# Moving three gate row quarters from ahead of the levels into levels 1 to 3 of the second chunk's recursion

## The edit

The three last quarters of the gate's second half and second token tile are no longer issued between the start value (`X0`) and the levels. One of them is issued between the first and the second products of each of the levels 1 to 3 (`v` = 0, 1, 2). Nothing else is changed.

```diff
                     full(blocks(b, 0, lambda i, ps: w_XX[ps, g, 1, i, :], lambda i, ps: cst("ident64")[ps, :]),
                          ("X0", l, tt, g))
-                if tt:
-                    gate_rows(l, 1, 1, (1, 2, 3))
                 for v in range(LEVELS - 1):
                     for g in range(2):
...
                         value_rows(l, v - 3)
+                    if tt and v < 3:
+                        gate_rows(l, 1, 1, (v + 1,))
                     for g in range(2):
```

## What the kernel has to compute

```python
gate_logits = h @ wl[:, c3:]
def step(state, inp):
    r_t, w_t, k_t, v_t, a_t, b_t = inp
    sa = jnp.einsum('bhij,bhj->bhi', state, a_t)
    state = (state * w_t[:, :, None, :] + sa[..., None] * b_t[:, :, None, :]
             + v_t[..., None] * k_t[:, :, None, :])
    return state, jnp.einsum('bhij,bhj->bhi', state, r_t)
...
gate = jax.nn.sigmoid(gate_logits[..., i * D_MODEL:(i + 1) * D_MODEL])
term = gate * (y_b @ w_branch[layer, i])
merged = term if merged is None else merged + term
...
x = x + merged @ w_out[layer]
```

## The kernel as it stood

| | |
|---|---|
| three runs, median | 2036.34 us (2035.37 to 2040.27) |
| profiled execution, its own time | 2041.21 us |
| its span | 2039.4 us |
| TensorE matmul busy | 1932.7 us (95%) |
| VectorE busy | 1602.3 us (79%) |
| ScalarE busy | 1225.4 us (60%) |
| mean granted TensorE clock | 0.976 of full speed |

### One profiled run, no edit

How to read it: one execution, slowest core, us unless ns; L and a number is a source line. 1 busy time by engine, 2 the same in 40 slices (tenths; PEclk the granted TensorE clock), 3 DMA queues, 4 the chain that set the end, 5 groups by cost and what they waited for, 6 DMA issues and landing times.

```text
span 2039.4 us, 32968 instructions
## 1 busy us (share of the span) xinstructions
PE 1932.7 (95%) x12612; PEld 1645.6 (81%) x12612; DVE 1602.3 (79%) x1928; ACT 1225.4 (60%) x1448; POOL 37.6 (2%) x58
## 2 busy tenths in 40 slices
PE   7998989899999998899799999999999999999996
PEld 7986878699989887787688787887878878788785
DVE  5768566565548787656499998999989999899996
ACT  5545244444446452244377787777877778787774
POOL 0000000000000010000000000000000000000000
PEclk9999989999989999989799999999999999999998
DMA  7443017355444431145199998999989999899992
GB/s 252 144 166 120 29 49 260 124 197 176 145 153 136 156 126 60 44 170 201 50 367 361 338 371 308 374 358 340 370 310 371 351 345 379 304 370 350 345 372 106
DMA packets 212856, 486.80 MB, mean 239 GB/s; under 512 B 10544, under 2 KB 14768, under 8 KB 212560
## 3 DMA queue, kind: packets, MB, share of 16 engines
q1 hardware_dynamic: 207952, 481.14, 65.1%
q10 hardware_dynamic: 4736, 3.40, 0.6%
HBM read 483.46 MB, written 1.05 MB: 238 GB/s over the span
## 4 chain that ended last, share of the span: by engine, by line
PE 78%; DVE 11%; issue 5%; ACT 4%; POOL 1%; DMA 0%; DVEq 0%; SPq 0%; ACTq 0%; POOLq 0%
PE bank L1321 9%; PE bank L1323 9%; PE bank L1322 9%; PE bank L1314 4%; PE bank L1316 4%; PE bank L1315 4%; PE bank L623 2%; PE bank L941 2%; PE bank L624 2%; PE bank L625 2%; PE bank L1200 2%; PE bank L1203 2%; PE bank L1202 2%; DVE split L2472 2%; PE bank L1252 2%
## 5 line engine op out<-in xcount | busy, mean ns | idle before, releaser
L2472 DVE TENSOR_TENSOR split<-slab,split 128x1024 fp32r<-128x1024 f32 x672 | 799.2, 1220 | 48.5 <-ACT split L1808 28.5
L1808 ACT CAST split<-slab 128x1024 fp32r<-128x1024 f32 x672 | 696.9, 1050 | 153.5 <-PE bank L1323 94.0
L1321 PE MATMUL bank<-split 128*128 128x512 f32 x896 | 356.6, 398 | 13.2 <-DVE split L2472 13.2
L1323 PE MATMUL bank<-split 128*128 128x512 f32 x896 | 350.7, 391 | 0.0
L1322 PE MATMUL bank<-split 128*128 128x512 f32 x896 | 349.5, 390 | 0.0
L2161 DVE TENSOR_TENSOR split<-slab,split 128x1024 fp32r<-128x1024 f32 x122 | 148.3, 1223 | 129.8 <-ACT split L1689 128.9
L1689 ACT CAST split<-slab 128x1024 fp32r<-128x1024 f32 x122 | 126.9, 1048 | 162.9 <-PE bank L1203 61.1
L1321 PEld LDWEIGHTS bank<-split 128*128 128x128 f32 x896 | 168.7, 188 | 51.2 <-DVE split L2472 17.6
L1323 PEld LDWEIGHTS bank<-split 128*128 128x128 f32 x896 | 168.5, 188 | 36.7
L1322 PEld LDWEIGHTS bank<-split 128*128 128x128 f32 x896 | 168.9, 188 | 33.3
L1500 ACT CAST slab_r<-slab 128x1024 fp32r<-128x1024 f32 x116 | 120.6, 1052 | 114.3 <-PE bank L612 69.8
(11 more groups left out here) (349 smaller groups left out, 3177.9 us busy)
## 6 DMA issues: line engine op xcount, KB each, us to landing
slab<-in_moe_wg SPq DMA_DIRECT2D x112, 1024.0 KB, 7.2
slab<-in_moe_wu SPq DMA_DIRECT2D x112, 1024.0 KB, 7.4
slab<-in_moe_wd SPq DMA_DIRECT2D x112, 1024.0 KB, 7.1
slab<-in_w_in SPq DMA_DIRECT2D x32, 2048.0 KB, 8.2
slab<-in_w_branch SPq DMA_DIRECT2D x6, 2048.0 KB, 8.9
slab<-in_ffn_wg SPq DMA_DIRECT2D x5, 2048.0 KB, 7.9
slab<-in_ffn_wu SPq DMA_DIRECT2D x5, 2048.0 KB, 7.7
slab<-in_ffn_wd SPq DMA_DIRECT2D x5, 2048.0 KB, 7.9
```

Source lines behind the costliest of these rows:

```text
L1321: mm(out[:, :], e_xh[:, par, kt, :], hi[:, ws], start=kt == 0, stop=False)
L1323: m = mm(out[:, :], e_xh[:, par, kt, :], lo[:, ws], start=False, stop=kt == KT - 1)
L1808: up(copy(ring(i)[0], e_raw[h % RAW][:, (i % 2) * QUARTER:(i % 2 + 1) * QUARTER]), "m_hi")
L2472: up(TTo(lo, e_raw[h % RAW][:, (i % 2) * QUARTER:(i % 2 + 1) * QUARTER], plain(hi), ALU.subtract), "m_lo")
```

## Timing with the edit

New time over old: 0.9967, so close to no change.

The kernel after the change took 2031.76 us (median of 20 runs, 2026.26 to 2036.35) against 2038.62 us (20 runs, 2035.0 to 2048.0): ratio 0.9967, 95% interval 0.9957 to 0.9978. That is faster by 6.9 us; the forecast was 2035.9 us, within 2032 to 2040. The profiled execution took 2029.33 us, its span is 2027.5 us, at a mean granted clock of 0.982 (0.976 before). The profiled execution before took 2041.21 us, so the two profiles lie 11.9 us apart and the medians 6.9 us: what the profiles show came in a part of the runs only.

What follows compares the result with a forecast made beforehand. It took TensorE and VectorE handing each other small work in turn as the bound, TensorE's idle time as all to win. 0.6 us less 0.4 us gave 0.2 us a layer, 0.4 us in all: 2035.9 us, range 2032 to 2040.

Steps and rivals of the forecast that it cites:

- the slab's release: Behind the last moved quarter: its freed slab is refilled some 8 us later, but first needed 23 us later; no gain counted.
- TensorE's 3.3 us of idle time in a layer: Second chunk's levels, layer 0: beside 16.1 us of 64-row matmuls, this idle time was all the change could win there.
- the pause of 1.19 us in level 2: TensorE's pause in the levels that nothing explains; expected to stay, at another place.
- the quarters hide nothing: Three quarters, 1.44 us each, cover nothing before the levels or within them; the 4.3 us come back by level 3.
- VectorE's earlier start: Levels start about 4 us earlier; half of VectorE's 1.24 us lateness before the last level, 0.6 us a layer, gained.
- changes between kinds of matmuls: Quarters placed in the levels make TensorE switch matmul kind more often; 0.4 us set against the 0.6 us gain.

## Review

### Why the prediction was wrong

The kernel became 6.9 us faster (2031.76 against 2038.62 us, ratio 0.9967, 0.9957 to 0.9978) where 0.4 us were forecast; the time lies just below the range.

**The main cause is TensorE's clock, which fell to half behind the levels less often, and the later refill of a slab is enough to bring that about.** The last of the moved quarters frees a weight slab, and SyncE refills it with 2 MB as soon as it is free. The change moved that transfer from 250.28 to 258.57 us. With that transfer alone delayed, to 259.25 us, and TensorE's list left as it was, the kernel took 2027.19 us, ratio 0.9957 (0.9943 to 0.997): the whole gain. Most of it is the clock. In the profiled execution before, the granted clock stood at 0.50 from 274 to 291 us in layer 0 and from 861 to 878 us in layer 1, over the products behind the levels (the chunk's last matmuls ahead of the next gate) and the start of that gate; with the change, and with the refill alone delayed, neither layer had such a stretch. On one chip the kernel before itself took 2028.52 and 2029.26 us in its two runs at a mean clock of 0.983, and 2043.45 to 2045.31 us in five runs at 0.974 or 0.975: the median tells how often the clock falls. That the later refill is enough is shown; that the change gained by it alone is not, as its quarters in the levels also did away with a pause of TensorE (below).

Point by point:

- **That the slab's release would not matter.** This step failed: refilling the slab some 8 us later was put at nothing. The prediction asked only whether the data would come in time for their use, 23 us later, and that was right: nothing waits for them. It did not ask what the transfer meets while it runs. With the transfer alone moved, 12 of 12 runs had a mean clock of 0.981 or more, where the kernel before had 7 of 21 on the same chip.
- **That TensorE's 3.3 us of idle time in a layer were all that could be won.** This failed with it: the sum was made for the levels alone and at the full clock. 7.23 us were won in layer 0 from the start value to the next turn (55.66 to 48.43 us), of which 0.59 us in the levels up to level 5.
- **That the pause of 1.19 us in level 2 would stay at another place.** It did not: the longest pause of that kind is 0.3 us after the change. With the refill alone delayed it fell to 0.43 us at its place. The transfer can only be a part of it: in ten profiled layers with the early refill and no dense matmuls in level 2, seven had a pause of 0.9 to 1.6 us and three one of 0.43 us. Its idle time is not the cause of the clock: with six useless dense matmuls added in level 2 the pause was 0.3 us, and the clock still fell in both layers, at 2044.96 us.
- **That the quarters hide nothing, in the old place or the new one.** Nothing speaks against it. One quarter moved alone gave 2029.84 us and all three as one block in level 3 gave 2027.91 us, so spreading them is worth nothing by itself; these kernels have in common that the last quarter, and so the refill, comes late.
- **That VectorE's earlier start is worth about 0.6 us a layer, less 0.4 us for changes between kinds of matmuls.** The levels up to level 5 gained 0.59 us net in layer 0, not by this way. VectorE's lateness ahead of level 5 did not shrink (1.24 us before, 1.36 us after); what shortened the levels was the pause that went away, and it is luck that the net gain has the forecast's sign.

The rival that dense matmuls among the small ones hold the clock, by which the spread quarters would be the cause, fell: six useless dense matmuls in the place of the moved quarter gave 2038.62 us, against 2036.69 us before on that chip, and six in each of the three levels, the change's own mix with the refill early but with longer levels, gave half clock in both layers and 2052.83 us. The Trainium skill, page "TensorE: Matmul & The Clock Gate", Part 1, says that a monitor sets the clock, at one of two levels, by how busy TensorE has been. The two levels agree with the rows here (0.50 in the long falls, 1.00 around them). With the refill alone delayed TensorE's list is unchanged, but not how busy it was: from 250 to 258 us it worked for 7.31 us, against 6.55 before. So these runs do not speak against the rule, and they do not show that the transfer acts on the clock in another way.

What stays open is how the refill reaches the clock. The clock fell at 274 us, when the transfer had long ended (its traffic is over by 258 us). The profiles point to a way by time, which no run tested by itself: TensorE's pauses make the levels longer, and the products behind them begin later. From the start value's first matmul to the first of these products the kernel before took 28.08 and 28.00 us in its two layers, the change 27.49 and 27.51 us, and the kernel with the refill alone delayed 27.97 us (a short dip of the clock included) and 26.96 us. In eleven profiled kernels, of two layers each, all ten layers with a long fall took 28.00 us or more, and ten of the twelve without one took less (the two others 28.20 and 29.86 us). The layers with the early refill divide in the same way: ten of the eleven at 28.00 us or more fell, and none of the three below. The useless matmuls in level 2 did away with the pause but not with its time: they left 28.50 us. A kernel with the refill late and the levels lengthened by as much would tell the transfer from the time.

So an early refill is not always followed by a fall: with the three quarters as a block in level 1 and the refill at 250 us, the products came after 27.01 us, 5 of 12 runs kept 0.983 or more, and the kernel gained 4.4 us (2032.51 against 2036.95). And a late one does not always prevent it: 8 of 20 runs of the change had a mean clock of 0.978 or 0.979.

### What to carry to other kernels

When an instruction moves, list everything that its semaphore releases, transfers included, and ask what these will run beside in their new place, not only whether they arrive in time. Look at the time of a stretch too, and not only at its order: one kernel here fell to half the clock in the layer whose levels were longer by 0.4 us, and not in the other. A stretch of small matmuls on TensorE is a place to look at the granted clock before summing durations: a list of durations at full clock is no bound for what a change can win or lose there. A gain that comes with a reordering should be tried with the release alone moved; here one wait on SyncE did as much as the reordering. When work is added in the place of a pause, the time is kept, so such a run tests the idle time and not the time.

### What the runs showed of the hardware that was not expected

- A 2 MB transfer of 8 us, out of TensorE's way as far as semaphores go, changed how TensorE was clocked: with it at 250 us the clock was at half from 274 to 291 us in the profiled execution, with it at 259 us it was not, the same list of matmuls in both. Whether it acts on the clock itself, or by the time that TensorE's levels take beside it, is not shown. Over eleven profiled kernels, the four with the refill at or after 258 us, the change among them, show none of the long falls in their 8 layers, and the others show them in 10 of 14 layers.
- Work on TensorE can cost more than its length: six useless dense matmuls, 1.65 us in the trace, in each of two layers, in level 2, made the kernel 9 us slower (2044.96 against 2035.96 us), with no run at a clock of 0.981 or more.
- A run of small matmuls paused for 1.2 us with nothing to wait for while the transfer ran, and for 0.43 us with the transfer moved; in three layers of other kernels it was 0.43 us with the transfer early too.
- The time from the start value to the products behind the levels tells which layers fell: 28.00 to 31.69 us in the ten with a long fall, 26.96 to 27.97 us in ten of the twelve without. One kernel, with useless dense matmuls before level 5, shows both: 27.88 us and no fall in layer 0, 28.32 us and a fall in layer 1.
